# Splitting the scan's first weight blocks inside attention's last units

## Chip, cores and metric

One core of one Trainium2 chip (trn2). The metric is the device time of one launch in microseconds (us): the median of several runs, and beside it one profiled execution from which all rows below come.

## What is computed

One layer of a hybrid backbone on 1024 latent and 128 context tokens (width 1024): a half-step SwiGLU FFN, then a mixing layer, then a second half-step FFN, each with its residual and layer norm. The mixing layer has one input projection, whose columns go to a bidirectional gated linear recurrence (HGRN2, 4 heads of 128) and to grouped attention (8 query heads, 2 kv heads of 64), and one output projection over both.

```
hq, hi, hff, hfb, hgate, aq, ak, av = split_in(h @ w_in)
q = silu(hq); v = hi                                  # scan: per head, 128 columns each
f = lb + (1 - lb) * sigmoid(hf)                       # one gate for each direction
o_f, s_f = hgrn2_scan(q, 1 - f, log(f), v, s0)        # forward, and backward on flipped tokens
o = rms_norm(o_f + o_b, norm_g) * silu(hgate)
o_att = block_attention(q_a, k_all, v_all)            # softmax over cached and latent keys
y = concatenate([o, o_att]) @ w_out
```

## The kernel before

Products run on TensorE (PE in the rows) as three fp16 products of a high and a low part ("hi", "lo") of both factors. A weight block is loaded as fp32 (`scan_raw`), its largest magnitude is found (`largest`, a reduction on VectorE, DVE in the rows), spread over the partitions by a matmul with the identity (`spread_max`, line 117), turned into a power of two (`power_of_two`, line 110), and the block is split: the high half on ScalarE (ACT), `raw * scale` to fp16, and then the low half on VectorE, `raw * scale - hi`.

The program's parts end and begin with all engines together. The part of interest ends with attention (class `Attention`) and the next one is the scan (`hgrn_phase`).

**Attention** goes through 18 units, u = 0 to 17: a tile of 128 queries by one kv head. Units 0 to 15 are latent and have ten key tiles; units 16 and 17 are context and have one. Each engine has its own order written out by hand (`tensor`, `scalar`, `vector`, `pool`). In a unit TensorE turns the tiles of the exponentials (`turn(u, n)`, line 1179), ScalarE copies the high part (`probs_hi`, line 1274), VectorE subtracts for the low part (`probs_lo`, line 1355), and TensorE multiplies by the values (`values(u, n)`, line 1191). Two PSUM banks are taken in turn by these tiles (`bank_of`): a turn waits for the low part of the tile two places before it. Scores of the next unit are laid between (`main`, `tails`, line 1136), their minimum on VectorE (`least`, line 1343) and the exponential on ScalarE (`exponents`, line 1259). At a unit's end ScalarE copies the lower half of the output (`low_half`, line 1287), VectorE adds it to the upper (`add_halves`, line 1374), and GpSimd (POOL) multiplies by the inverse sums; `values(u + 1, 0)` waits for that addition, as the output has one bank. In VectorE's list `add_halves(u - 1)` stands behind `probs_lo(u, 3)`, and `probs_lo(u - 1, 9)` is the first entry of unit u.

The scan's first head has five weight blocks: V (0), F1 (1), F0 (2), Q (3), G (4). They are loaded during attention, the last two after the query rows have been rotated in unit 13. Their maxima, one instruction for each block (`next_weight_max`), stand at the end of units 12, 13, 14, 16 and 17 on VectorE.

**The scan** starts with five spreading matmuls (line 2886) and a wait for `ready` on TensorE; GpSimd raises `ready` when it has made the masks and constants. VectorE reduces the spread maxima and makes the scales (`power`, lines 3248 and 3250), then ScalarE splits V, F0, Q, F1 (`split`, line 3070), VectorE follows (line 3236), and TensorE projects: 9 units of V (line 2903), then 3 each of F0, Q and F1 (line 2906), in two output banks that ScalarE empties (`evacuate`, lines 3057 and 3061). Then `scan_head(0)` begins. The counters `w_scale`, `w_hi` and `w_lo` count scales and split halves, `left` the emptied banks. The next head's weights are loaded by SP into `scan_raw` as each block's split is done.

Of the kernel before, what the change touches and what calls it, by code (L numbers as in the profile page):

```python
# [16 lines left out]
ALU = mybir.AluOpType  # L17
ACT = mybir.ActivationFunctionType
# [6 lines left out]
P = 128  # L25
# [91 lines left out]
def spread_max(nc, K, out, column):  # L117

    return nc.tensor.matmul(out, column.broadcast_to([P, P]), K.ident[:], start=True, stop=True)  # L119
# [902 lines left out]
class Attention:  # L1022
# [10 lines left out]
    def __init__(self, K, nc, banks, qkv, ring_at):  # L1033
# [22 lines left out]
            sem(n) for n in ("scores", "score_tails", "score_min", "exp", "inverse"))  # L1056
        self.pv, self.low_out, self.added, self.scaled = sem("pv"), sem("low_copied"), sem("o_added"), sem("o_scaled")
        self.next_in, self.next_late, self.next_max = sem("scan_w_loaded"), sem("scan_w_late"), sem("scan_w_max")
        self.tiles = [len(self.keys(u)) for u in range(self.NU)]
# [97 lines left out]
    def tails(self, pe, u, pair):  # L1157
# [8 lines left out]
        self.scores(u, 2 * pair + 1, 1280, 0, 256).then_inc(self.s_tail, 1)  # L1166

    def tensor(self, pe):

# [37 lines left out]
        for u in range(NU):  # L1207
# [9 lines left out]
            turn(u, 4)  # L1217
            turn(u, 5)
            tails(pe, u + 1, 1)
            values(u, 0)  # L1220
# [41 lines left out]
    def scalar(self, act):  # L1262
# [34 lines left out]
        for u in range(NU):  # L1297
# [14 lines left out]
            self.exponents(act, u + 2, 0)  # L1312
            probs_hi(u + 1, 1)
            low_half(u)

    def keys_lo(self, dve, kv, b):
# [28 lines left out]
    def vector(self, dve):  # L1345
# [37 lines left out]
        for u in range(NU):  # L1383
# [18 lines left out]
            if u in (12, 13, 14):  # L1402
                next_weight_max(u - 12)
            elif u in (16, 17):
                next_weight_max(u - 13)
        add_halves(NU - 1)
# [1243 lines left out]
def hgrn_phase(nc, K, place, banks):  # L2650

    with ExitStack() as ctx:
        sem = lambda n: K.semaphore(f"scan_{n}")
        raw, rmax = K.scan_raw, K.scan_rmax
        W = [[place(f"scan_w_{s}_{x}", [P, KT, P], F16) for x in ("hi", "lo")] for s in range(5)]
        wmax, wq = place("scan_w_max", [P, 5]), place("scan_w_unit", [P, 5])
        ws, winv = ([place(f"scan_w_{n}_{i}", [P, 5]) for i in range(2)] for n in ("scale", "inverse"))
        spread = place("scan_w_max_spread", [P, 5 * P])
# [36 lines left out]
        mix_parts = ((0, 2, 3), (1, 4), (5, 6, 7))  # L2695
        first_max, w_turned = K.wide[3][:, 0:5 * P], sem("first_w_max_spread")
        w_max, w_stored, w_spread, w_scale = sem("w_max"), sem("w_max_stored"), sem("w_max_loaded"), sem("w_scaled")
# [186 lines left out]
        def _(pe):  # L2884
            for b in range(NBLK):
                last = nc.tensor.matmul(first_max[:, b * P:(b + 1) * P], rmax[:, b:b + 1].broadcast_to([P, P]), K.ident[:],
                                        start=True, stop=True)
            last.then_inc(w_turned, 1)
            pe.wait_ge(ready, 1)

# [141 lines left out]
            for b in (F0, Q_, F1):  # L3032
                project(0, b, 0, 1, 2)
            for h in range(HGH):
                scan_head(h)
# [3 lines left out]
        def _(act):  # L3039
            act.sem_inc(left, FREE)  # L3040
            act.wait_ge(lbs, 1)
            for d in range(2):
# [21 lines left out]
            def split(n, b):  # L3064
                if n >= HGH:
                    return
                act.wait_ge(w_scale, 1 if n == 0 else 2 * n + (b == G_))
                if n:
                    act.wait_ge(acc_p, ring_at[n - 1, b, COUNT[b] - 1] + 1)
                nc.scalar.activation(W[b][0][:], raw[:, b], ACT.Copy, scale=ws[n % 2][:, b:b + 1]).then_inc(w_hi, 1)  # L3070
# [134 lines left out]

            split(0, V_)
            split(0, F0)
            split(0, Q_)
            split(0, F1)
            evacuate(0, V_, *range(NT))  # L3210
            split(0, G_)
            evacuate(0, F0, 0, 1, 2)
# [14 lines left out]
        def _(dve):  # L3227
# [211 lines left out]

            dve.wait_ge(w_turned, 1)  # L3440
            power(0, 0, NBLK, first_max.rearrange("p (j q) -> p j q", q=P))
            dve.wait_ge(lbs, 2)
            split(0, V_)
            link(nc.vector.tensor_scalar(lb[:, 2], lb[:, 1], -1.0, None, ALU.mult))
            columns(0)
            split(0, F0)
            split(0, Q_)
            split(0, F1)
            row_max(1, 0, V_, F0, Q_, F1).then_inc(w_max, 1)
            split(0, G_)  # L3450
            row_max(1, 1, G_).then_inc(w_max, 1)
            weight_scale(1, 0)
            gates(0, 0)
            split(1, V_)
# [36 lines left out]
def program(nc, K):  # L3491
# [19 lines left out]
    K.mix_raw = [nc.alloc_sbuf_tensor_at(f"mixout_w_raw_{k}", [P, D], F32, offset=SCAN_RAW_AT + 4096 * k if k < 5 else mix_at + 4096 * (0, 2, 3)[k - 5])  # L3511
                 for k in range(KT)]
    K.mix_omax, K.mix_wmax, K.mix_wq, K.mix_ws = (K.cols[:, C_BMOD + i * KT:C_BMOD + (i + 1) * KT] for i in range(4))
    with ExitStack() as ctx:
        psum = ctx.enter_context(nc.psum_tensor("psum", [P, 4096], F32))
        K.score_banks = psum[:, 0:2560]
        K.wide = [psum[:, 1024 * i:1024 * (i + 1)] for i in range(4)]
        banks = [psum[:, 512 * i:512 * (i + 1)] for i in range(8)]
# [49 lines left out]
```

## Time and profile before

| | us |
|---|---|
| median of 3 runs | 2629.99 (2628.56 to 2631.22) |
| profiled execution | 2627.32 |
| its span, first to last instruction | 2625.6 |
| TensorE busy | 2451.6 (93%) |
| VectorE busy | 1925.7 (73%) |
| ScalarE busy | 827.6 (32%) |
| GpSimd busy | 186.5 (7%) |
| granted TensorE clock, mean | 0.97 |

A busy share is an average over the span. What a change in one stage is worth is read in that stage, from the timelines of its engines: which instruction waits for which, and what stands in line behind it. In a timeline each row has the start in us, the duration in us, the engine, the line, the operation with what it writes and reads, the number of such instructions in a row (x4; the duration then goes from the first start to the last end), and in brackets the idle time before it with what ended it. Consecutive instructions of one engine overlap by about 0.1 us. The granted clock is 1 at the full clock (2.4 GHz) and 0.5 at half of it.

### The profile page before, as it was taken

What the parts mean: (1) busy time and instruction counts of PE and PEld (TensorE: products, weight loads), DVE (VectorE), ACT (ScalarE), POOL (GpSimd) and SP (SyncE); (2) the same over time, 40 slices, a digit from 0 to 9 for tenths busy, and PEclk for the clock granted to TensorE, in tenths of its full rate; (3) what the DMA queues carried; (4) which work ended last, traced back from release to release, by engine and by line L of the source; (5) the groups of instructions that cost most, each with busy time, mean ns of one, the idle gap of its engine ahead of it and who ended that gap; (6) DMA issues with size and microseconds to landing.
All of it is one profiled execution on the core that took longest, in us unless ns stands there. A gap on an engine that the chain in (4) does not pass through costs nothing. (4 is left out here: it accounts for less than half of the span.)

```text
span 2625.6 us, 38449 instructions
## 1 busy us (share of the span) xinstructions
PE 2451.6 (93%) x15508; PEld 1500.0 (57%) x15508; DVE 1925.7 (73%) x2867; ACT 827.6 (32%) x1313; POOL 186.5 (7%) x220
## 2 busy tenths in 40 slices
PE   7999999999999787999799889899899999999987
PEld 2555555555555466777576666545455555555543
DVE  4687777789576766888648658798877676677687
ACT  2411111111121345777644454623222121122220
POOL 0000000000000022222200000311000000000002
PEclk9999999999999889999899999899999999999998
DMA  8133322331212111000120111231211111111001
GB/s 329 49 113 97 97 83 94 97 113 62 67 36 85 63 37 27 1 1 1 31 67 15 42 45 37 69 102 49 65 48 48 48 33 47 48 48 38 26 25 65
DMA packets 151085, 160.55 MB, mean 61 GB/s; under 512 B 11767, under 2 KB 128403, under 8 KB 149922
## 3 DMA queue, kind: packets, MB, share of 16 engines
q1 hardware_dynamic: 150946, 158.61, 19.1%
q8 instruction: 98, 1.61, 0.3%
q14 instruction: 41, 0.34, 0.0%
HBM read 148.47 MB, written 10.12 MB: 60 GB/s over the span
## 5 line engine op out<-in xcount | busy, mean ns | idle before, releaser
L2010 PE MATMUL psum<-act_hi,ffn_win_hi 128*128 128x384 f16 x2064 | 675.2, 327 | 4.8 <-DVE ffn_win_lo L2334 2.4
L2010 PE MATMUL psum<-act_lo,ffn_win_hi 128*128 128x384 f16 x2064 | 674.8, 327 | 0.0
L2010 PE MATMUL psum<-act_hi,ffn_win_lo 128*128 128x384 f16 x2064 | 674.7, 327 | 0.0
L2210 ACT ACTIVATE ffn_silu<-psum,ffn_win_inverse 128x384 f32<-128x384 f32 x132 | 76.3, 578 | 1061.5 <-PE psum L2010 1057.8
L2402 DVE SCALAR_TENSOR_TENSOR Y<-psum,ffn_h_unit,Y 128x512 f32<-128x512 f32 x324 | 239.8, 749 | 108.2 <-PE psum L2055 106.2
L2055 PE MATMUL psum<-ffn_wout_hi,ffn_h_hi 128*128 128x512 f16 x720 | 278.1, 386 | 7.5 <-issue 5.3
L2010 PEld LDWEIGHTS psum<-act_hi,ffn_win_hi 128*128 128x128 f16 x2064 | 202.5, 98 | 139.1 <-DVE ffn_win_lo L2334 2.8
L2010 PEld LDWEIGHTS psum<-act_hi,ffn_win_lo 128*128 128x128 f16 x2064 | 202.5, 98 | 134.7 <-issue 2.0
L2010 PEld LDWEIGHTS psum<-act_lo,ffn_win_hi 128*128 128x128 f16 x2064 | 202.5, 98 | 133.9 <-issue 1.5
L2055 PE MATMUL psum<-ffn_wout_lo,ffn_h_hi 128*128 128x512 f16 x720 | 277.7, 386 | 0.0
L2055 PE MATMUL psum<-ffn_wout_hi,ffn_h_lo 128*128 128x512 f16 x720 | 277.2, 385 | 0.0
L2367 DVE SCALAR_TENSOR_TENSOR ffn_h_even<-psum,ffn_win_inverse,ffn_silu 128x384 f32<-128x384 f32 x72 | 44.2, 614 | 123.5 <-ACT ffn_silu L2210 123.3
L2055 PEld LDWEIGHTS psum<-ffn_wout_hi,ffn_h_hi 128*128 128x128 f16 x720 | 71.7, 100 | 97.3 <-issue 10.9
L2906 PE MATMUL psum<-act_hi,scan_w_hi 128*128 128x384 f16 x384 | 125.4, 326 | 0.0
L2906 PE MATMUL psum<-act_lo,scan_w_hi 128*128 128x384 f16 x384 | 125.2, 326 | 0.0
L2906 PE MATMUL psum<-act_hi,scan_w_lo 128*128 128x384 f16 x384 | 125.2, 326 | 0.0
L2190 ACT ACTIVATE ffn_win_hi<-ffn_win_raw,ffn_win_scale 128x2048 f16<-128x2048 f32 x44 | 87.7, 1994 | 115.9 <-DVE ffn_win_inverse L2328 90.0
L429 DVE SCALAR_TENSOR_TENSOR mod_sums<-w_mod,silu_cond,mod_sums 128x1024 f32<-128x1024 f32 x98 | 122.8, 1277 | 0.0
L2055 PEld LDWEIGHTS psum<-ffn_wout_hi,ffn_h_lo 128*128 128x128 f16 x720 | 71.5, 99 | 88.1 <-issue 5.7
L1343 DVE TENSOR_REDUCE score_min<-psum 128x1 f32<-128x1280 f32 (+1 forms) x72 | 97.5, 1354 | 33.1 <-PE psum L1136 22.2
L1355 DVE TENSOR_TENSOR probsT_lo<-psum,probsT_hi 128x512 fp32r<-128x512 f32 x162 | 105.5, 683 | 19.7 <-ACT probsT_hi L1274 19.5
L2055 PEld LDWEIGHTS psum<-ffn_wout_lo,ffn_h_hi 128*128 128x128 f16 x720 | 71.6, 99 | 83.3 <-issue 4.6
(379 smaller groups left out, 4298.3 us busy)
## 6 DMA issues: line engine op xcount, KB each, us to landing
ffn_win_raw<-in_w_in SPq DMA_DIRECT2D x88, 512.0 KB, 5.1
w_mod<-in_w_mod SPq DMA_DIRECT2D x36, 1024.0 KB, 5.0
ffn_wout_raw<-in_w_out SPq DMA_DIRECT2D x44, 512.0 KB, 4.1
scan_w_raw<-in_w_mix SPq DMA_DIRECT2D x20, 512.0 KB, 5.3
x_after<-Y SPq DMA_DIRECT2D x9, 512.0 KB, 2.6
mixout_residual<-x_after SPq DMA_DIRECT2D x9, 512.0 KB, 3.5
Y<-in_x_sample SPq DMA_DIRECT2D x8, 512.0 KB, 11.6
ffn_residual<-in_x_sample SPq DMA_DIRECT2D x8, 512.0 KB, 3.3
```

The lines of the kernel that those rows point to most:

```text
L429: ins = nc.vector.scalar_tensor_tensor(acc, w, factor, acc, ALU.mult, ALU.add)
L1343: self.nc.vector.tensor_reduce(self.low[:, u % 2, s:s + 1], self.score_view(u, s), AX_X, ALU.min).then_inc(self.s_min, 1)
L1355: nc.vector.tensor_tensor(self.pt[g % self.NPT][1][:], self.T[i % 2], self.pt[g % self.NPT][0][:].bitcast(F32), ALU.subtract).then_inc(sel ...
L2010: last = nc.tensor.matmul(bank[:, 0:CH], win[b][w][:, half, k, :], K.A[a][:, k, c * CH:(c + 1) * CH], start=(n == 0), stop=(n == 3 * KT - 1))
L2055: last = nc.tensor.matmul(py[m % 3], h[a][:, b, t * P:(t + 1) * P], wout[w][:, b, 0 if mod else int(t == CTX_T), half * 512:(half + 1) * 512],
L2190: nc.scalar.activation(win[par][0][:], wraw[par][:], ACT.Copy, scale=ws[:, par:par + 1]).then_inc(in_hi, 1)
L2210: nc.scalar.activation(sa[s][:], pa[s][:, 0:CH], ACT.Silu, scale=winv[:, b:b + 1]).then_inc(silu, 1)
L2367: nc.vector.scalar_tensor_tensor(dst, pu[s][:, 0:CH], winv[:, b:b + 1], sa[s][:], ALU.mult, ALU.mult).then_inc(hprod, 1)
L2402: ins = nc.vector.scalar_tensor_tensor(dst, py[m % 3], hq[:], dst, ALU.mult, ALU.add)
L2906: last = nc.tensor.matmul(proj[u % 2][:, 0:CH], w[x][:, k, :], K.A[y][:, k, i * CH:(i + 1) * CH], start=(m == 0), stop=(m == 3 * KT - 1))
```

## The change

The five maxima are all found by the end of unit 14 (three stand there now). In unit 15, behind `turn(15, 5)`, TensorE spreads them; at the unit's end VectorE makes the scales and the low half of block V, ScalarE its high half ahead of `low_half(15)`. At the end of unit 16 ScalarE makes the high halves of F0, Q and F1 behind `low_half(16)`, VectorE the low halves. The halves lie where the scan has them, over the query rows, which are used up by then; the spread maxima lie in score banks that the context units leave free. In the scan TensorE begins with the projections and waits for `ready` behind the first 18 of them, VectorE waits for `ready` ahead of its first gates, and the counts of scales and split halves are raised at the start by what is done already; only G is still split there, on ScalarE ahead of the first evacuation.

```diff
+    def spread_weights(self, pe):
+        K = self.K
+        pe.wait_ge(self.next_max, 5)
+        pe.wait_ge(self.ex, NKV * CTX_T * self.HPK)
+        for b in range(5):
+            last = spread_max(self.nc, K, K.first_spread[:, b * P:(b + 1) * P], K.scan_rmax[:, b:b + 1])
+        last.then_inc(self.next_spread, 1)
+
+    def next_weights_hi(self, act, *blocks):
+        K = self.K
+        for b in blocks:
+            act.wait_ge(self.qkv.q_steps, self.qkv.ROPE * NT)
+            act.wait_ge(self.next_scale, 1)
+            self.nc.scalar.activation(K.scan_W[b][0][:], K.scan_raw[:, b], ACT.Copy, scale=K.first_ws[:, b:b + 1]).then_inc(self.next_hi, 1)
+
+    def next_weights_lo(self, dve, n, b):
+        K = self.K
+        dve.wait_ge(self.next_hi, n + 1)
+        self.nc.vector.scalar_tensor_tensor(K.scan_W[b][1][:], K.scan_raw[:, b], K.first_ws[:, b:b + 1], K.scan_W[b][0][:],
+                                            ALU.mult, ALU.subtract).then_inc(self.next_lo, 1)
+
+    def next_weights_scale(self, dve):
+        K, nc, link = self.K, self.nc, Chain(dve, self.next_chain)
+        dve.wait_ge(self.next_spread, 1)
+        link(nc.vector.tensor_reduce(K.first_wmax, K.first_spread.rearrange("p (j q) -> p j q", q=P), AX_X, ALU.max))
+        power_of_two(nc, link, K.first_wmax, K.first_wq, K.first_ws)
+        nc.vector.tensor_scalar(K.first_winv, K.first_wq, K.unit_a[:, 1:2], None, ALU.mult).then_inc(self.next_scale, 1)
...
@@ Attention.tensor, in unit u
             turn(u, 5)
+            if u == NU - 3:
+                self.spread_weights(pe)
             tails(pe, u + 1, 1)
             values(u, 0)
@@ Attention.scalar, end of unit u
             probs_hi(u + 1, 1)
+            if u == NU - 3:
+                self.next_weights_hi(act, 0)
             low_half(u)
+            if u == NU - 2:
+                self.next_weights_hi(act, 2, 3, 1)
@@ Attention.vector, end of unit u
             self.least(dve, u + 2, 0)
             if u in (12, 13, 14):
                 next_weight_max(u - 12)
-            elif u in (16, 17):
-                next_weight_max(u - 13)
+                if u == 14:
+                    next_weight_max(3)
+                    next_weight_max(4)
+            if u == NU - 3:
+                self.next_weights_scale(dve)
+                self.next_weights_lo(dve, 0, 0)
+            elif u == NU - 2:
+                for n, b in ((1, 2), (2, 3), (3, 1)):
+                    self.next_weights_lo(dve, n, b)
         add_halves(NU - 1)
@@ hgrn_phase, tensor
-            for b in range(NBLK):
-                last = nc.tensor.matmul(first_max[:, b * P:(b + 1) * P], rmax[:, b:b + 1].broadcast_to([P, P]), K.ident[:],
-                                        start=True, stop=True)
-            last.then_inc(w_turned, 1)
-            pe.wait_ge(ready, 1)
...
             for b in (F0, Q_, F1):
                 project(0, b, 0, 1, 2)
+            pe.wait_ge(ready, 1)
             for h in range(HGH):
                 scan_head(h)
@@ hgrn_phase, scalar
             act.sem_inc(left, FREE)
+            act.sem_inc(w_hi, 4)
             act.wait_ge(lbs, 1)
...
-                if n:
+                if n and (n, b) != (1, V_):
                     act.wait_ge(acc_p, ring_at[n - 1, b, COUNT[b] - 1] + 1)
...
-            split(0, V_)
-            split(0, F0)
-            split(0, Q_)
-            split(0, F1)
+            split(0, G_)
             evacuate(0, V_, *range(NT))
-            split(0, G_)
             evacuate(0, F0, 0, 1, 2)
@@ hgrn_phase, vector
-            dve.wait_ge(w_turned, 1)
-            power(0, 0, NBLK, first_max.rearrange("p (j q) -> p j q", q=P))
+            dve.sem_inc(w_scale, 1)
+            dve.sem_inc(w_lo, 4)
             dve.wait_ge(lbs, 2)
-            split(0, V_)
             link(nc.vector.tensor_scalar(lb[:, 2], lb[:, 1], -1.0, None, ALU.mult))
             columns(0)
-            split(0, F0)
-            split(0, Q_)
-            split(0, F1)
             row_max(1, 0, V_, F0, Q_, F1).then_inc(w_max, 1)
             split(0, G_)
             row_max(1, 1, G_).then_inc(w_max, 1)
             weight_scale(1, 0)
+            dve.wait_ge(ready, 1)
             gates(0, 0)
```

## Rows read from the trace of the kernel before

**Rows 1.** Stretches: length, busy time (count) of each engine, granted clock, DMA share, GB/s

```profile
1290.00:1300.00 10.00, 2.84 (x13) 1.50 (x10) 4.55 (x7) 3.38 (x7) 3.44 (x5) 0.68 0.00 0
1300.00:1307.70 7.70, 2.48 (x10) 2.23 (x11) 2.98 (x7) 4.45 (x8) 3.08 (x12) 0.50 0.07 19
1307.70:1320.00 12.30, 12.29 (x196) 12.30 (x197) 4.92 (x10) 4.17 (x9) 0.00 (x0) 0.88 0.65 173
1320.00:1350.00 30.00, 30.00 (x202) 18.56 (x200) 15.18 (x22) 14.85 (x18) 0.00 (x0) 1.00 0.19 47
```

**Rows 2.** Timeline of PE, end of attention to first projection: start, duration, instruction, idle before

```profile
1294.33 1.05 PE L1199 MATMUL psum<-ident,prob_sum_inverse 128*64 128x128 f32 x4
1300.73 2.48 PE L2886 MATMUL psum<-ident,act_units 128*128 128x128 f32 x10 [5.35 <-PEq L3487]
1307.71 0.26 PE L2903 MATMUL psum<-scan_w_hi,act_hi 128*128 128x128 f16 x1 [4.50 <-issue]
```

**Rows 3.** Timeline of DVE, start of the scan

```profile
1303.24 0.83 DVE L3248 TENSOR_REDUCE scan_w_max<-psum 128x5 f32<-128x640 f32 x1 [5.93 <-PE psum L2886]
...
1306.32 1.28 DVE L3236 SCALAR_TENSOR_TENSOR scan_w_lo<-scan_w_raw,scan_w_scale,scan_w_hi 128x1024 f16<-128x1024 f32 x1 [1.33 <-ACT scan_w_hi L3070]
...
1308.97 3.67 DVE L3236 SCALAR_TENSOR_TENSOR scan_w_lo<-scan_w_raw,scan_w_scale,scan_w_hi 128x1024 f16<-128x1024 f32 x3 [0.16 <-DVE head_cols L3265]
```

**Rows 4.** Timeline of ACT, start of the scan

```profile
1300.76 1.28 ACT L3043 ACT_TABLE_LOAD   x1 [4.16 <-PEq L3487]
...
1305.03 4.27 ACT L3070 ACTIVATE scan_w_hi<-scan_w_raw,scan_w_scale 128x1024 f16<-128x1024 f32 x4 [2.48 <-DVE scan_w_inverse L3250]
1310.46 0.37 ACT L3057 ACTIVATE scan_v<-psum,scan_w_inverse 128x128 f32<-128x128 f32 x1 [1.17 <-PE psum L2903]
```

**Rows 5.** Timeline of DVE, attention's units 14 to 17

```profile
1271.12 1.21 DVE L124 TENSOR_REDUCE act_units<-scan_w_raw 128x1 f32<-128x1024 f32 x1
1272.24 1.28 DVE L1355 TENSOR_TENSOR probsT_lo<-psum,probsT_hi 128x512 fp32r<-128x512 f32 x2
1274.53 0.69 DVE L1355 TENSOR_TENSOR probsT_lo<-psum,probsT_hi 128x512 fp32r<-128x512 f32 x1 [1.01 <-ACT probsT_hi L1274]
...
1284.44 0.29 DVE L1343 TENSOR_REDUCE score_min<-psum 128x1 f32<-128x128 f32 x1 [0.27 <-PE psum L1136]
1285.53 1.45 DVE L1355 TENSOR_TENSOR probsT_lo<-psum,probsT_hi 128x512 fp32r<-128x512 f32 x2 [0.80 <-ACT probsT_hi L1274]
...
1290.77 1.21 DVE L124 TENSOR_REDUCE act_units<-scan_w_raw 128x1 f32<-128x1024 f32 x1
1292.02 0.69 DVE L1355 TENSOR_TENSOR probsT_lo<-psum,probsT_hi 128x512 fp32r<-128x512 f32 x1
...
1293.23 1.20 DVE L124 TENSOR_REDUCE act_units<-scan_w_raw 128x1 f32<-128x1024 f32 x1
1296.63 0.68 DVE L1374 TENSOR_TENSOR pv_sum<-psum,pv_low_half 64x512 f32<-64x512 f32 x1 [2.20 <-ACT pv_low_half L1287]
```

**Rows 6.** Timeline of PE, attention's units 15 to 17

```profile
1273.27 0.60 PE L1179 MATMUL psum<-ident,probs 128*128 128x128 f32 x4
...
1278.03 0.47 PE L1191 MATMUL psum<-probsT_hi,v_hi_lo 128*128 128x512 f32 x1
...
1286.84 0.39 PE L1191 MATMUL psum<-probsT_hi,v_hi_lo 128*128 128x512 f32 x1
...
1293.45 0.65 PE L1191 MATMUL psum<-probsT_hi,v_hi_lo 128*128 128x512 f32 x1 [2.10 <-DVE pv_sum L1374]
```

**Rows 7.** Timeline of PE, three spreading matmuls (six instructions) and the next

```profile
739.62 0.83 PE L119 MATMUL psum<-ident,qkv_w_row_max 128*128 128x128 f32 x6
740.29 0.38 PE L2055 MATMUL psum<-ffn_wout_hi,ffn_h_hi 128*128 128x512 f16 x1
```

**Rows 8.** Timeline of ACT, exponent of unit 17 and low half of unit 16

```profile
1286.40 0.20 ACT L1259 ACTIVATION_READ_ACCUMULATOR probs<-psum,score_min 128x1 f32 x1
...
1292.01 0.58 ACT L1287 COPY pv_low_half<-psum 64x512 f32<-64x512 f32 x1
```

More of the change, by code:

```diff
@@ L1057, in __init__ @@
         self.pv, self.low_out, self.added, self.scaled = sem("pv"), sem("low_copied"), sem("o_added"), sem("o_scaled")
+        self.next_spread, self.next_scale, self.next_hi, self.next_lo, self.next_chain = (
+            sem(n) for n in ("scan_w_spread", "scan_w_scaled", "scan_w_hi", "scan_w_lo", "scan_w_chain"))
         self.next_in, self.next_late, self.next_max = sem("scan_w_loaded"), sem("scan_w_late"), sem("scan_w_max")
@@ L2654, in hgrn_phase @@
         raw, rmax = K.scan_raw, K.scan_rmax
-        W = [[place(f"scan_w_{s}_{x}", [P, KT, P], F16) for x in ("hi", "lo")] for s in range(5)]
+        W = K.scan_W
+        place.at += 5 * 4096
         wmax, wq = place("scan_w_max", [P, 5]), place("scan_w_unit", [P, 5])
-        ws, winv = ([place(f"scan_w_{n}_{i}", [P, 5]) for i in range(2)] for n in ("scale", "inverse"))
+        ws, winv = ([first, place(f"scan_w_{n}", [P, 5])] for n, first in (("scale", K.first_ws), ("inverse", K.first_winv)))
         spread = place("scan_w_max_spread", [P, 5 * P])
@@ L2695, in hgrn_phase @@
         mix_parts = ((0, 2, 3), (1, 4), (5, 6, 7))
-        first_max, w_turned = K.wide[3][:, 0:5 * P], sem("first_w_max_spread")
         w_max, w_stored, w_spread, w_scale = sem("w_max"), sem("w_max_stored"), sem("w_max_loaded"), sem("w_scaled")
@@ L3512, in program @@
                  for k in range(KT)]
+    K.scan_W = [[nc.alloc_sbuf_tensor_at(f"scan_w_{b}_{x}", [P, KT, P], F16, offset=mix_at + 4096 * b + 2048 * i)
+                 for i, x in enumerate(("hi", "lo"))] for b in range(5)]
+    K.first_wq, K.first_ws, K.first_winv = (K.cols[:, C_BMOD + 56 + 5 * i:C_BMOD + 61 + 5 * i] for i in range(3))
+    K.first_wmax = K.cols[:, C_C:C_C + 5]
     K.mix_omax, K.mix_wmax, K.mix_wq, K.mix_ws = (K.cols[:, C_BMOD + i * KT:C_BMOD + (i + 1) * KT] for i in range(4))
@@ L3516, in program @@
         K.score_banks = psum[:, 0:2560]
+        K.first_spread = psum[:, 512:512 + 5 * P]
         K.wide = [psum[:, 1024 * i:1024 * (i + 1)] for i in range(4)]
```

## Prediction, made before the changed kernel was run

> **What bounds the kernel now.** I read the profile page first (TensorE is busy 93% of the span, and the span's fortieths show no stage where it is far from that), then the busy times by stretch around the place that the change touches, then the timelines of TensorE, VectorE and ScalarE there. From 1307.7 us on TensorE is busy without a hole, 12.29 of 12.30 us and then 30.00 of 30.00 [rows 1]: the first head's projections are bound by TensorE, so a later start of the first one moves all that follows. Ahead of it is a hole: 2.84 us busy in 1290 to 1300 and 2.48 in 1300 to 1307.7 [rows 1]. It has two halves. Up to 1300.73 attention's last two units run, the context units 16 and 17, with one key tile each: a chain of short steps from engine to engine, on which nobody is busy half the time. Then the scan's block starts (both blocks end and begin with all engines together), and from 1300.73 to the first projection at 1307.71, 6.98 us, TensorE only spreads five maxima and waits [rows 2]: reduction and power of two on VectorE from 1303.24 [rows 3], the high half of block V on ScalarE from 1305.03 [rows 4], its low half on VectorE from 1306.32 [rows 3]. The other three blocks' high halves, and their low halves from 1308.97 for 3.67 us, lie beside the first projections and cost nothing [rows 3, 4].
>
> **What is removed.** In the new kernel TensorE's first instruction of the scan is a projection; `ready` is moved behind the first 18, and the weight counts are raised at once. So the 6.98 us between the two starts go. This is the whole gain. ScalarE's load of the sigmoid table (1.28 us), its four sigmoids and the split of block G (4.27 / 4 = 1.07) now stand ahead of its first evacuation, some 3 us in all (estimated). The first unit is there 2.75 us after the first projection [rows 2, 4] (1307.71 to 1310.46), and two output banks give another unit's time, so I cost them at nothing; without that cover they would cost those 3 us. The loads for head 1 are queued earlier on SP, as they need not wait for splits any more; what they feed is used long after TensorE's projections, so nothing is gained.
>
> **What is added, in the order of time.** All of it lies in attention's last units, on in-order engines, ahead of steps that the chain needs. I replay it with the durations of the trace.
>
> (a) *Two more maxima at the end of unit 14.* A maximum takes 1.12 us from start to start (1271.12 to 1272.24) [rows 5]. In units 16 and 17 they stood in holes: the one at 1290.77 ends as the tile it precedes arrives (1292.02), the one at 1293.23 has two microseconds of idle time behind it [rows 5]. In unit 14 they stand before `probs_lo(14, 9)`, now at 1272.24 + 2.24 = 1274.48. TensorE's turn of the next tile, `turn(15, 1)` at 1273.27 [rows 6], needs that tile's bank: 1274.48 + 0.69 [rows 5] + 0.1 for the signal (as from VectorE's first low half, 1306.32 + 1.28, to the projection at 1307.71) [rows 2, 3] = 1275.27. That is 2.00 us later. VectorE's next step waited 1.01 us for ScalarE, which waited for this very turn [rows 5], so the delay runs on: **+2.00**. The least it can be is 0, if the later waits swallowed it, the most 2.24.
>
> (b) *Five spreading matmuls in unit 15,* behind `turn(15, 5)`. They wait for nothing, as the maxima lie behind VectorE's work that TensorE already waited for. `values(15, 0)` starts directly behind that turn, at 1278.03 [rows 6]. At the full clock six such instructions take 739.62 to 740.29, 0.112 each [rows 7]; ten (the page counts two to a matmul) take **+1.12**. At the half clock they took 2.48 [rows 2], the upper bound; zero if TensorE had slack there, which the row does not show.
>
> (c) *Scale, one high half and one low half at the end of unit 15.* `least(17, 0)` ends at 1284.73 [rows 5]. From the start of the reduction to that of the high half 1.79 us went by (1303.24 to 1305.03) [rows 3, 4], which makes 1286.5; ScalarE is free from its exponent at 1286.51 (the end of the row less the overlap of a tenth that instructions in a row show) [rows 8]. VectorE's low half began 1.29 us after the high half (1305.03 to 1306.32), so 1287.80, and holds it to 1289.00 (spacing of the three: (3.67 - 1.28) / 2 = 1.20) [rows 3]. Only then come `probs_lo(15, 9)` and `(16, 0)`, before at 1285.53 [rows 5]. Queued behind them on VectorE are unit 16's minima and `add_halves(15)`; TensorE waits with `values(15, 9)`: 1289.00 + 0.69 + 0.1 = 1289.79 in place of 1286.84 [rows 6]. **+2.95**, on top of (a) and (b).
>
> (d) *Three high and three low halves at the end of unit 16.* ScalarE makes them behind `low_half(16)` at 1292.01 [rows 8]: the first starts at 1292.59, VectorE's low halves 1.29 later, at 1293.88, and go on for 3 x 1.20 = 3.60 us, to 1297.48 (ScalarE, at 1.07 a block, is ahead of them). In VectorE's order they stand ahead of unit 17's `probs_lo(17, 0)` (1292.02) and `add_halves(16)` behind it [rows 5], for which TensorE's `values(17, 0)` at 1293.45 waits [rows 6], and behind that the whole rest of the chain. 1297.48 - 1292.02: **+5.46**. This is the dearest term: three of the four blocks were free where they stood, beside the projections. It would be 0 if they stood behind `add_halves(16)`; they don't.
>
> Sum: 2.00 + 1.12 + 2.95 + 5.46 = 11.53 added, 6.98 removed, **+4.55**.
>
> (e) *TensorE's clock.* After the waits of units 16 and 17 the granted clock falls to half (mean 0.68 in 1290 to 1300, then 0.50) [rows 1], and a value pair that starts with 0.47 us at 1278.03 starts with 0.65 at 1293.45 [rows 6]. Term (c) puts a wait of 2.95 us into unit 16, which ran at full clock. If the clock falls there, the three TensorE steps of its chain (`values(15, 9)`, `values(16, 0)` with the score behind it, `turn(17, 0)`) take some 0.4 us more each: 0 to 1.3 us, estimated; I take half, +0.65. The projections start at the half clock in either kernel (0.88 in 1307.7 to 1320) [rows 1], so that costs nothing new. The Trainium skill (TensorE: Matmul & The Clock Gate, HAM oscillation — how this bites in real kernels) speaks against this change: idle gaps of TensorE between short bursts bring it back to the throttled rate, and the price is paid with each gap. By that the sum would stand at its upper end, +5.85; if the trace of after keeps full clock to the end of unit 16, at +4.55. No row of before shows which.
>
> Forecast: +4.55 + 0.65 = +5.2 us. On the profiled execution (span 2625.6, 2627.32 in all) that is 2632.5; it ran 2.7 us under the median of the runs, 2629.99. A difference carries over to the median: **2635.2 us**.
>
> **Rivals.** *Delays swallowed.* Units 15 and 16 have waits on VectorE (1.01 us before 1274.53, 0.80 before 1285.53) [rows 5] that may take up (a) and part of (c), since chains that I took for one could run side by side. For it: these waits exist. Against: each is a wait for a step that itself stands behind the delayed one. Without (a) and a third of (c), without the clock: 4.55 - 2.00 - 0.98 = +1.57, 2631.6.
>
> *The holes hide the splits* (the other side). VectorE is busy 4.55 of 10 us in 1290 to 1300, ScalarE 3.38 [rows 1]; were (c) and (d) to run in those holes, with only (b) exposed, the time would be 2629.99 - 6.98 + 1.12 = 2624.1. The point of decision is where `probs_lo(17, 0)` and `add_halves(16)` stand: the scan's start must come under 1.7 us later than before for a gain of 0.2%, and (d) alone is three times that. For it: holes big enough. Against: engines take their instructions in order, and VectorE's big holes, 2.20 us before 1296.63 and 5.93 before 1303.24 [rows 3, 5], lie behind those steps.
>
> *The clock falls early and rises late.* All of (e), and the projections need twice as long as the 2.6 to 3 us that they took to reach the full clock: at half speed another 1.5 us. 4.55 + 1.3 + 1.5 = +7.35, 2637.3.
>
> *The scan does not start with a projection:* one of the raised counts comes late or ScalarE holds the output banks through table load and split; of the 3 us above one may show, +6.2, 2636.2. I count it with the one above.
>
> **How the numbers follow.** About what a measurement of this kernel can tell from no change is 0.2%, 5.3 us: faster is under 2624.7, slower over 2635.3. Forecast 0.55 (its own range 2633.5 to 2636.9, a little under half of it over the line); late clock or late start 0.20, all slower; swallowed 0.18, all within; hidden splits 0.07, nearly all faster. So slower 0.25 + 0.20 = 0.45, faster 0.06, the rest, 0.49, within. The range reaches from the swallowed case's low side, 2629.5, to 2639, beyond the late clock's value, and leaves out the hidden splits and the tails.
>
> **What would show it.** Right: from the last maximum of unit 14 to the scan's first instruction the time grows from 29.6 us to about 41, with VectorE's three low halves in a row ahead of `probs_lo(17, 0)` and TensorE idle before `values(17, 0)` for over 7 us where it was 2.1; the first projection is the scan's first matmul. Each term is the shift of one row: `turn(15, 1)`, `turn(15, 6)`, `values(15, 9)`, `values(17, 0)`. Behind the first projection both traces should run alike. Wrong: if that stretch grows by less than 7 us, the order on VectorE is not what I read; if the scan itself becomes shorter, work taken from its start was on a chain that I did not see.

## The result, and the profile after

| | us |
|---|---|
| before, median of 20 runs | 2630.51 (2628.12 to 2632.13) |
| after, median of 20 runs | 2636.07 (2630.3 to 2646.87) |
| ratio, with its 95% interval | 1.0025 [1.0015, 1.0035] |
| profiled execution before / after | 2627.32 / 2633.93 |
| span before / after | 2625.6 / 2632.2 |
| mean granted clock before / after | 0.970 / 0.967 |

The change costs 5.6 us by the medians (forecast 5.2) and 6.6 by the profiled executions. To see where, I cut the span in five stages: A up to attention's first low half of the query rows, B from there to ScalarE's first instruction of the scan, C to the first F0 projection, D to the last state of the scan, E to the end. The change touches the end of B and the start of C. Busy times by stretch, TensorE alone (stretch, length, busy and count, granted clock, DMA share, GB/s), of before:

```profile
988.30:1302.10 313.80, 272.65 (x1655) 0.97 0.04 10
1302.10:1321.20 19.10, 14.60 (x223) 0.78 0.43 116
1321.20:1689.80 368.60, 327.63 (x3320) 0.95 0.12 34
```

and of after:

```profile
0.00:988.40 988.40, 939.57 (x5355) 0.97 0.29 94
988.40:1315.00 326.60, 277.06 (x1670) 0.95 0.04 9
1315.00:1327.70 12.70, 12.70 (x209) 0.90 0.68 174
1327.70:1696.60 368.90, 327.88 (x3320) 0.94 0.12 34
1696.60:2632.20 935.60, 897.45 (x4963) 0.98 0.17 53
```

B is 12.8 us longer, C 6.4 shorter, the other three together 0.2 longer. In C, TensorE now has no hole at all (12.70 busy of 12.70): what the change was to remove at the scan's start is gone. It is paid for twice over ahead of it. VectorE's timeline of after, units 14 to 17 (columns as in [rows 5], which these lines answer to; all stages up to here are 0.16 us later than before):

```profile
1271.28 3.46 DVE L124 TENSOR_REDUCE act_units<-scan_w_raw 128x1 f32<-128x1024 f32 x3
1274.65 1.28 DVE L1395 TENSOR_TENSOR probsT_lo<-psum,probsT_hi 128x512 fp32r<-128x512 f32 x2
...
1283.82 1.29 DVE L1395 TENSOR_TENSOR probsT_lo<-psum,probsT_hi 128x512 fp32r<-128x512 f32 x2 [1.61 <-ACT probsT_hi L1310]
...
1291.18 1.28 DVE L1191 SCALAR_TENSOR_TENSOR scan_w_lo<-scan_w_raw,param_cols,scan_w_hi 128x1024 f16<-128x1024 f32 x1 [1.30 <-ACT scan_w_hi L1185]
1292.39 1.28 DVE L1395 TENSOR_TENSOR probsT_lo<-psum,probsT_hi 128x512 fp32r<-128x512 f32 x2
...
1294.52 0.68 DVE L1414 TENSOR_TENSOR pv_sum<-psum,pv_low_half 64x512 f32<-64x512 f32 x1
...
1297.72 0.18 DVE L1402 RECIPROCAL prob_sum_inverse<-prob_sums 128x4 f32<-128x4 f32 x1 [0.52 <-ACT probs L1295]
1301.18 3.67 DVE L1191 SCALAR_TENSOR_TENSOR scan_w_lo<-scan_w_raw,param_cols,scan_w_hi 128x1024 f16<-128x1024 f32 x3 [3.29 <-ACT scan_w_hi L1185]
1304.77 0.68 DVE L1395 TENSOR_TENSOR probsT_lo<-psum,probsT_hi 128x512 fp32r<-128x512 f32 x1
1305.37 0.67 DVE L1414 TENSOR_TENSOR pv_sum<-psum,pv_low_half 64x512 f32<-64x512 f32 x1
```

The three low halves (1301.18, 3.67 us) stand ahead of `probs_lo(17, 0)` at 1304.77 and `add_halves(16)` at 1305.37. VectorE is idle 3.29 us before them, waiting for ScalarE's high half, while `probs_lo(17, 0)`, whose data are there from 1299.49 on, waits in line behind. TensorE's timeline of after ([rows 6] and [rows 2] of before):

```profile
1275.39 0.66 PE L1213 MATMUL psum<-ident,probs 128*128 128x128 f32 x4 [1.80 <-DVE probsT_lo L1395]
...
1280.49 1.28 PE L119 MATMUL psum<-ident,act_units 128*128 128x128 f32 x10
1281.53 0.48 PE L1225 MATMUL psum<-probsT_hi,v_hi_lo 128*128 128x512 f32 x1
...
1293.12 0.50 PE L1225 MATMUL psum<-probsT_hi,v_hi_lo 128*128 128x512 f32 x1 [2.60 <-DVE probsT_lo L1395]
...
1306.19 0.77 PE L1225 MATMUL psum<-probsT_hi,v_hi_lo 128*128 128x512 f32 x1 [7.34 <-DVE pv_sum L1414]
...
1313.86 0.29 PE L2945 MATMUL psum<-scan_w_hi,act_hi 128*128 128x128 f16 x1 [5.62 <-DVEq L3481]
```

Three waits, 1.80, 2.60 and 7.34 us, each for a VectorE step with work of the split queued ahead of it (maxima, a low half, three low halves), against none, none and 2.10 before [rows 6]. The scan's first TensorE instruction is a projection, 0.28 us after GpSimd's first (1313.58):

```profile
1313.58 0.20 POOL L2890 MEMSET zero_state<- 128x128 f32 x1 [1.65 <-POOLq L3524]
```

### The profile page after: what moved, and what is told of

The parts are those of the page before. It is cut to its first block and busy times, and to the rows that moved or that the text cites. A ratio compares the mean times of both kernels' runs of the same rounds, so it can differ in the third digit from the quotient of the medians.

```text
span 2632.2 us, 38456 instructions
## 1 busy us (share of the span) xinstructions
PE 2454.7 (93%) x15508; PEld 1501.7 (57%) x15508; DVE 1925.9 (73%) x2867; ACT 828.0 (31%) x1313; POOL 186.8 (7%) x220
## 3 DMA queue, kind: packets, MB, share of 16 engines
q8 instruction: 98, 1.61, 0.3%
```

## The experiments

The theory: B grows by the sum of the four terms, each set by what is queued on VectorE or TensorE ahead of a step that the chain needs, and TensorE's clock adds to it. The rivals: the delays are swallowed in part; the splits would be free at another place; the difference comes from the clock or the loads behind the scan's start. Since the stages that a kernel does not touch turned out to vary by several microseconds, each experiment is read by stage first. Differences of the profiled executions to that of before, in us; each ratio is to runs of before that were taken along with the experiment, whose medians are 2630.07 to 2630.51:

| | A | B | C | D | E | median (runs) | ratio to before [95%] |
|---|---|---|---|---|---|---|---|
| before itself | 988.3 | 313.8 | 19.1 | 368.6 | 935.8 | 2630.51 (20) | |
| after | +0.1 | +12.8 | -6.4 | +0.3 | -0.2 | 2636.07 (20) | 1.0025 [1.0015, 1.0035] |
| lo_behind_add | -2.9 | +8.0 | -6.1 | -1.6 | +4.8 | 2633.09 (11) | 1.001 [1.0001, 1.0019] |
| small_max | +2.9 | +10.8 | -5.4 | +3.7 | +2.3 | 2640.96 (6) | 1.0035 [1.0023, 1.0047] |
| v_only | +1.0 | +8.4 | -6.0 | +3.1 | +0.4 | 2633.83 (11) | 1.0013 [1.0004, 1.0022] |
| v_in_holes | +2.5 | +0.5 | -5.5 | +3.7 | +2.3 | 2628.31 (11) | 0.999 [0.9981, 0.9999] |
| kept_busy | +3.4 | +11.4 | -7.8 | 0.0 | -0.3 | 2632.75 (11) | 1.0009 [1.0, 1.0017] |
| holes_busy | -0.9 | +0.4 | -6.7 | +2.3 | -0.3 | 2625.8 (12) | 0.9983 [0.9971, 0.9995] |
| before_look | +1.4 | -0.2 | +0.2 | +0.1 | +0.1 | one run | |
| after_look | +1.0 | +12.7 | -6.4 | +0.3 | -0.3 | one run | |
| after_look2 | +4.5 | +12.2 | -6.0 | +3.0 | +0.3 | one run | |
| after_look3 | -0.9 | +12.0 | -6.4 | +0.3 | -0.2 | one run | |

**lo_behind_add: term (d) by its place.** The three low halves go behind `add_halves(16)`.

```diff
-            elif u == NU - 2:
+            elif u == NU - 1:
                 for n, b in ((1, 2), (2, 3), (3, 1)):
```

> The changed kernel with one thing moved: on VectorE the three low halves of F0, Q and F1 stand behind add_halves(16), in unit 17, in place of ahead of probs_lo(17, 0). Order theory (term d is a wait in line): probs_lo(17, 0) starts about 5.2 us earlier after unit 16's inverse than in the changed kernel, the low halves lie in VectorE's wait of 3.45 us before add_halves(17) and stick out by some 0.4 us, so the scan starts 4.8 us earlier and the median falls from 2636.1 to about 2631.3. Rival (the delays of the last units are swallowed and the cost comes from the scan's start, from its clock or the loads there): under 1.5 us of change, 2634.6 or more. Side question: the changed kernel's times spread from 2630 to 2647; if the burst of four weight loads at the scan's start makes that, it stays here, where the loads are as in the changed kernel.

VectorE's timeline of this kernel:

```profile
1293.84 0.18 DVE L1402 RECIPROCAL prob_sum_inverse<-prob_sums 128x4 f32<-128x4 f32 x1 [0.52 <-ACT probs L1295]
1295.64 0.69 DVE L1395 TENSOR_TENSOR probsT_lo<-psum,probsT_hi 128x512 fp32r<-128x512 f32 x1 [1.62 <-ACT probsT_hi L1310]
1296.25 0.68 DVE L1414 TENSOR_TENSOR pv_sum<-psum,pv_low_half 64x512 f32<-64x512 f32 x1
1297.30 4.44 DVE L1191 SCALAR_TENSOR_TENSOR scan_w_lo<-scan_w_raw,param_cols,scan_w_hi 128x1024 f16<-128x1024 f32 x3 [0.37 <-ACT scan_w_hi L1185]
```

`probs_lo(17, 0)` comes 1.80 us after unit 17's inverse (1293.84 to 1295.64); in after it was 7.05 (1297.72 to 1304.77). B is 4.8 us shorter than in after. So the dearest term comes from the order on VectorE. But B is still 8.0 over before: the other terms are not a shadow of this one. The median fell by 3.0, to 2633.09, between what the theory (2631.3) and the rival (2634.6) expected. The stages that the edit does not touch moved as much: in the profiled execution A and D are 4.5 us shorter than in before, E 4.8 longer.

**small_max: term (a).** The maxima of Q and G take 8 columns each.

```diff
-            largest(nc, K.scan_rmax[:, b:b + 1], K.scan_raw[:, b].rearrange("p k n -> p (k n)")).then_inc(self.next_max, 1)
+            part = K.scan_raw[:, b].rearrange("p k n -> p (k n)")
+            largest(nc, K.scan_rmax[:, b:b + 1], part if b < 3 else part[:, 0:8]).then_inc(self.next_max, 1)
```

> The changed kernel with the two maxima that were moved into unit 14 taken over 8 columns of 1024 (so the scales of Q and G come from a part of the block; the rest of the work is all there). Order theory (term a): turn(15, 1) comes about 2.0 us earlier, and with TensorE's wait there gone its clock does not fall in unit 15, another 0.3 us; the median falls by 2.0 to 2.4, to about 2633.9. Rival (unit 15's waits swallow the delay): turn(15, 6) and the scan's start come less than 0.7 us earlier, 2635.4 or more. The spread of the times stays if the loads at the scan's start make it.

Its maxima on VectorE and `turn(15, 1)` on TensorE:

```profile
1274.03 1.34 DVE L124 TENSOR_REDUCE act_units<-scan_w_raw 128x1 f32<-128x1024 f32 x3
```

```profile
1276.19 0.60 PE L1213 MATMUL psum<-ident,probs 128*128 128x128 f32 x4
```

The turn stands 2.16 us behind the start of the maxima, as in before (1271.12 to 1273.27, 2.15) and not 4.11 as in after; TensorE does not wait there, the clock stays at 1.00 in unit 15, and B is 2.0 us shorter. From the start of the maxima to `least(17, 0)` at the end of unit 15 it is 2.5 us less (1274.03 to 1288.22, in after 1271.28 to 1287.96), the 2.0 and 0.5 that the clock had cost; unit 16 gives 0.5 back, as the clock falls earlier in it. The delay of (a) is not swallowed by later waits. The median says the opposite, 4.9 us more than after: A, D and E of its profiled execution are 8.9 us longer than before's. By the whole time alone this run would have refuted a term that its stage confirms.

**v_only: blocks F0, Q and F1 back in the scan.** Only V is split early.

```diff
-            if u == NU - 2:
-                self.next_weights_hi(act, 2, 3, 1)
...
-            elif u == NU - 2:
-                for n, b in ((1, 2), (2, 3), (3, 1)):
-                    self.next_weights_lo(dve, n, b)
...
-            act.sem_inc(w_hi, 4)
+            act.sem_inc(w_hi, 1)
...
-            dve.sem_inc(w_lo, 4)
+            dve.sem_inc(w_lo, 1)
```

(ScalarE splits F0 and Q ahead of the first three evacuations, F1 and G between the next; VectorE all but G behind `columns(0)`.)

> The changed kernel with only block V split in attention (units 14 and 15 as they are); F0, Q and F1 are split in the scan again, beside the projections of V, and the next head's loads wait for these splits again. Order theory: term d (5.25 us by the two traces) and the clock behind it go, the gain of the scan's start stays: 2636.1 less 5.2, 2630.9, no more than 1 us from the kernel before. Rival (splits in the last units are hidden, the scan's start pays): no change, or slower if the splits beside the projections hold ScalarE's evacuation. If the burst of four loads at the scan's start makes the times spread to 2647, the spread here is that of the kernel before, some 4 us.

C keeps its gain, -6.0: beside the projections these splits are free. B drops by 4.4 rather than by the whole of (d), as VectorE waits longer in unit 15 here:

```profile
1286.18 1.29 DVE L1393 TENSOR_TENSOR probsT_lo<-psum,probsT_hi 128x512 fp32r<-128x512 f32 x2 [2.83 <-ACT probsT_hi L1310]
```

In after VectorE waited 1.61 us at this place (1283.82); the clock fell for longer in this execution (0.50 over 1278 to 1284). D is 3.1 longer, which I had not expected, and the median misses the expectation by 2.9 us. The work put back is not needed for such a D: after_look2, the kernel after once more, has +3.0.

**v_in_holes: the other side.** As v_only, but nothing ahead of a step that the chain needs: the maxima of Q and G one by one behind units 15 and 16, the spread behind unit 17's first turn, V's high half behind `low_half(17)` and its low half behind `add_halves(17)`.

```diff
-            if u == NU - 3:
-                self.spread_weights(pe)
...
             turn(u + 1, 0)
+            if u == NU - 2:
+                self.spread_weights(pe)
...
-                if u == 14:
-                    next_weight_max(3)
-                    next_weight_max(4)
+            elif u in (NU - 3, NU - 2):
+                next_weight_max(u - 12)
-            if u == NU - 3:
+            if u == NU - 1:
                 self.next_weights_scale(dve)
-                self.next_weights_lo(dve, 0, 0)
         add_halves(NU - 1)
+        self.next_weights_lo(dve, 0, 0)
```

> Only V is split ahead of the scan, and every added step stands where its engine waits: the fourth and fifth maximum at the end of units 15 and 16, the spreading matmuls behind turn(17, 0), the scale behind add_halves(16), V's high half behind low_half(17), its low half behind add_halves(17). Order theory: the added steps cost 0.3 to 1 us, the 6.7 us ahead of the first projection still go, so about 2624.5, 6 us under the kernel before. Rival (the gain of the scan's start is given back later, or the clock at its start is worse): 2628 or more. The spread of the times is that of the kernel before if the burst of loads makes it, as the loads wait for splits here.

B is 0.5 us longer than before, C 5.5 shorter. So in these two stages the early split is worth 5 us where it stands in real holes. TensorE's timeline of this kernel:

```profile
1294.43 1.38 PE L119 MATMUL psum<-ident,act_units 128*128 128x128 f32 x10 [0.68 <-DVE act_units L124]
1295.85 0.47 PE L1225 MATMUL psum<-probsT_hi,v_hi_lo 128*128 128x512 f32 x1
...
1303.91 0.29 PE L2939 MATMUL psum<-scan_w_hi,act_hi 128*128 128x128 f16 x1 [6.91 <-DVEq L3480]
```

The ten spreading instructions now lie in a wait that TensorE had anyway. The whole time shows less of it: the median is 2628.31, 1.9 us under its own before, where 2624.5 was expected and the rival stood at 2628 or more. In the profiled execution, the slowest of the eleven, A, D and E are 8.5 us longer; how much of that comes without any edit is told below.

**kept_busy: the clock by itself.** The changed kernel with matmuls that nothing reads in the waits of units 15 to 17.

```diff
+        def keep_busy(n):
+            for _ in range(n):
+                nc.tensor.matmul(self.S5[:, 2048:2560], self.qT[1][0][:, 0:P], self.ks[0][:, 0:512], start=True, stop=True)
...
+            if u in (NU - 3, NU - 2):
+                keep_busy((6, 9)[u - NU + 3])
             turn(u, 1)
...
             inverse_rows(u)
+            if u == NU - 1:
+                keep_busy(12)
...
             turn(u + 1, 0)
+            if u == NU - 2:
+                keep_busy(20)
```

> The changed kernel with extra matmuls of 512 columns into an unused bank, which nothing reads, in TensorE's waits: 6 ahead of turn(15, 1), 9 ahead of values(15, 9), 20 behind turn(17, 0), 12 behind inverse_rows(17), each 0.23 us at the full clock and so shorter than the wait. Theory (term e: TensorE's clock falls in these waits and adds to the sum of terms a to d): the granted clock stays at 1 from unit 15 to the end of attention, the way from attention's first step to the scan's start falls from 12.8 us over the kernel before to about 11, near the 11.5 of the terms alone, less in unit 17, where the clock was low before too. Rival (the clock costs nothing on this chain, as TensorE waits anyway): no change, or longer by what the extra matmuls stick out. The median falls by 1 to 3 us if the scan behind it is the same.

TensorE by stretch, after first (units 15 and 16), then kept_busy (the same units, unit 17, and the projections):

```profile
1275.00:1276.00 1.00, 0.61 (x5) 1.00 0.00 0
1277.00:1278.00 1.00, 1.00 (x6) 0.50 0.00 0
1292.00:1294.00 2.00, 0.88 (x5) 0.93 0.00 0
1294.00:1296.00 2.00, 1.26 (x5) 0.50 0.00 0
```

```profile
1276.00:1282.00 6.00, 4.94 (x29) 1.00 0.00 0
1290.00:1294.00 4.00, 3.80 (x24) 1.00 0.00 0
1294.00:1300.00 6.00, 3.98 (x21) 1.00 0.00 0
1306.00:1312.00 6.00, 3.97 (x14) 0.72 0.00 0
1312.00:1320.00 8.00, 5.29 (x75) 1.00 0.34 92
```

In after the clock falls behind the 1.80 us wait of unit 15 and again behind the 2.60 us wait of unit 16; with the waits filled it stays at 1.00 there. It does not stay so to the end of attention, as I had expected: in unit 17 it falls for a while (0.72), and it is full again at the projections. How much of this is the filling's doing, the other executions of after tell. All four fall to half behind the 2.60 us wait of unit 16 and start the projections at half clock. But the fall in unit 15 is in two of them alone; in after_look2 and then after_look3 the stretch behind the same wait (1.81 and 1.79 us) runs at the full clock:

```profile
1281.00:1282.00 1.00, 0.68 (x6) 1.00 0.00 0
1275.70:1276.70 1.00, 0.69 (x8) 1.00 0.00 0
```

So the one traced execution of kept_busy shows the filling to keep the clock in unit 16 and at the projections, while unit 15 may have kept it without. B is 11.4 us over before, near the forecast's four terms without the clock (11.53), and C 1.4 shorter again, as the projections begin at the full clock. Together that is 2.8 us less than in after (2.0 to 2.8 less than in its four executions). The medians against their own befores fit, +2.7 in place of +5.6, though their intervals overlap.

**holes_busy: v_in_holes with the last wait filled.**

```diff
             inverse_rows(u)
+            if u == NU - 1:
+                keep_busy(16)
```

> v_in_holes with 16 extra matmuls (which nothing reads) behind inverse_rows(17), 3.7 us at the full clock, which TensorE waits out anyway. Theory: the idle time ahead of the first projection falls from 6.8 to 3.1 us, so the clock is still full at the first projection in some executions or rises sooner; 0 to 1.5 us faster than v_in_holes, 2627 to 2628. Rival (it falls anyway): no change.

```profile
1293.20 3.88 PE L1238 MATMUL psum<-k_stack,qT_hi 128*128 128x512 f32 x16
1300.41 0.23 PE L2945 MATMUL psum<-scan_w_hi,act_hi 128*128 128x128 f16 x1 [3.33 <-DVEq L3486]
```

The first line of its TensorE timeline is the filling, the second the first projection, 0.23 us where v_in_holes had 0.29. C is 1.2 us shorter than in v_in_holes, B unchanged. With 2625.8 us, a ratio of 0.9983 [0.9971, 0.9995], it is the fastest of all, ahead of both kernels. That median lies between two groups, six runs from 2618.0 to 2624.0 and six from 2627.6 to 2631.2. So of the 2.5 us under v_in_holes (0 to 1.5 were expected) only the 1.2 in C are shown to be the filling's.

**Unchanged kernels again.** One more execution of before and three of after, to see what varies without any edit.

> The kernel before once more, for the same question. Theory: stage times differ from the first trace by up to some us where TensorE's clock falls, in the scan and behind it, while attention's last four units agree to 0.5 us. Rival: all stages agree to 0.5 us, so that differences of several us in the scan of the other kernels come from their own edits.

> The changed kernel once more, for the cause of its spread (2630 to 2647). Theory: the falls of TensorE's clock come at other points and last longer or shorter in each execution, also in stages that the change does not touch; attention's start to the scan's start is again 12 to 13.5 us longer than before, and what differs from the first trace lies in the stages at half clock. Rival (the loads in a burst at the scan's start disturb some executions): the difference lies at the scan's start, or in waits for DMA.

> The changed kernel a third time, to meet an execution from the upper part of its spread (six of twenty above 2641). Theory: such an execution has attention and the scan's start as before (12.5 to 13.5 us longer, 5.5 to 6.5 shorter) and loses its time in the untouched stages at half clock: 2 to 4 us each ahead of attention, in the scan behind its first projections and behind it, as in small_max. Rival: it loses the time in attention's last units or at the scan's start.

> The changed kernel a fourth time; the same question and the same expectations as for after_look2.

B and C are the same within 0.8 us in all four executions of after; A moved by up to 5.4 us and D by up to 2.7. Both ranges lie whole between after_look2 and after_look3, which ran on one chip. A stretch of the scan, 185 us into D in both, TensorE's row in before and then in after_look2:

```profile
1506.20:1526.20 20.00, 14.25 (x124) 0.91 0.12 34
```

```profile
1516.90:1536.90 20.00, 14.24 (x113) 0.83 0.12 34
```

The granted clock differs, 0.91 against 0.83, with the same loads, and 113 instructions run in place of 124. Added up from the trace's clock record, TensorE spends 38 to 41 us of D at half clock where D is 0 to +0.3, 47 where it is +3.0 to +3.7, and 32 in lo_behind_add, the shortest. A goes the same way, from 51 us at half clock where it is -2.9 (lo_behind_add) to 68 where it is +4.5 (after_look2).

What the half clock falls on counts as well as its length. holes_busy has 41 us of it in D, as after has, and a D that is 2.3 longer; 1.1 of that is lost in a stretch of 3 us, 135 us into D (before, then holes_busy):

```profile
1456.20:1459.20 3.00, 2.98 (x30) 0.70 0.11 32
```

```profile
1448.90:1451.90 3.00, 1.62 (x16) 0.52 0.01 5
```

And of the longer E of small_max, v_in_holes and lo_behind_add, 2.6 to 2.9 us arise in one stretch, 199 us into E, where these three alone are at half clock (before, then v_in_holes):

```profile
1888.80:1895.70 6.90, 5.75 (x27) 1.00 0.00 0
```

```profile
1890.00:1896.90 6.90, 5.43 (x13) 0.51 0.00 0
```

So the untouched stages differ by where TensorE's clock falls. One rival is not needed any more: that the longer D of v_only and v_in_holes is due to when head 1's loads are issued, since after_look2 has it with the loads of after. Three things stay open: what puts the falls where they are, and whether an edit ahead of them has a part in it (no unchanged kernel here had the longer E); why runs of after spread over 17 us and those of before over 4 (5 and 7 in further sets of 28 and 23); and whether v_only's longer D is in every one of its executions.

## Why the prediction was right

It held by its own steps, with one term too small in the profiled execution. Shifts from before to after, less the 0.16 us:

| step | row | forecast | measured |
|---|---|---|---|
| (a) two maxima | `turn(15, 1)`, 1273.27 to 1275.39 | +2.00 | +1.96 |
| (b) spreading | 1280.49 to 1281.53 | +1.12 | +1.04, of which 0.85 are added |
| (c) scale and V | `add_halves(15)`, 1288.11 to 1294.52, less what came before | +2.95 | +2.89 |
| (d) three low halves | `probs_lo(17, 0)`, 1292.02 to 1304.77, less what came before | +5.46 | +5.25 |
| scan start | first projection behind GpSimd's first, 7.02 to 0.28 | -6.98 | -6.74 |
| (e) clock in units 15, 16 | `values(15, 0)`, unit 17's inverse, `low_half(16)` | +0.65 | +1.6 |

- **What bounds it.** Right. From 1271.28, where the three maxima start, to the first projection at 1313.86 there are 42.6 us (29.6 before, forecast about 41), TensorE waits 7.34 us before `values(17, 0)`, and what ran beside the projections for nothing costs its full price ahead of them. v_only shows the reverse: put back there, it costs next to nothing again (C is 0.4 us longer than in after).
- **The chain.** That each wait on VectorE passes a delay on, and swallows nothing, was argued from single rows; small_max (2.5 us up to the end of unit 15, B -2.0) and lo_behind_add (B -4.8, and -4.0 to -4.7 against the later executions of after) show it. The rival of swallowed delays is out: B in kept_busy, at full clock through units 15 and 16, is 11.4 over before.
- **The holes.** I gave that rival little chance because of where the steps stand in VectorE's order. v_in_holes shows both halves of it: the holes are big enough (B +0.5), and the change does not use them.
- **The clock,** the term that was mis-sized. I allowed one fall, in unit 16, and between 0 and 1.3 us. In the profiled execution there were two: the clock fell also behind the 1.80 us wait that (a) makes in unit 15, which I had kept at full clock. With (b) adding 0.85 us at full clock (`turn(15, 5)` to `values(15, 0)` takes 0.68 in before and 1.53 in kept_busy), unit 15 lost 0.5 us to it, and unit 16 1.1 (0.64 to the inverse of unit 17, 0.45 more to `low_half(16)`): 1.6, over my upper end. after_look has the same. In after_look2 and after_look3, where unit 15 keeps the full clock, the term is 1.1, inside my range, and B is 0.6 and 0.8 shorter. The rule of the Trainium skill that I weighed (TensorE: Matmul & The Clock Gate, HAM oscillation — how this bites in real kernels), that the price is paid with each gap, agrees with the trace of after at both gaps, and with those of after_look2 and after_look3 at the second alone. A further 0.4 us went between the first projection and F0 (13.4 us before, 13.84 after): the half clock lasts 3.7 us into the projections, where it was 2.9. So the rival of a clock that falls early and rises late came true in part: 2.0 us over the sum without the clock, where it had 2.8.
- **Sum.** By the rows 1.96 + 0.85 + 0.5 + 2.89 + 1.1 + 5.25 + 0.1 (up to GpSimd's start) - 6.74 + 0.4 = +6.3, and 6.6 on the spans. Against the forecast, terms (a) to (d) are 0.6 us smaller, the gain is 0.2 smaller, and the clock costs 1.4 more, so that the errors cancel in part. The medians say +5.6, nearer to my 5.2 than the mechanism deserves, and that is luck: untouched stages move by more than that difference. The loads queued earlier and ScalarE's three microseconds ahead of its first evacuation cost nothing, as forecast: TensorE has no hole in C.

## What to carry to other kernels

Work that runs beside a stretch bound by TensorE is free there; moved ahead into a chain of short steps from engine to engine it costs its full length, and on in-order engines what counts is which steps stand behind it in line, not how idle the engine is. Look for the holes behind the last step that the chain needs, as in v_in_holes, and price each new wait of TensorE with the clock that it may lose behind it. Where a change is worth a few tenths of a per cent, compare the stages that it touches before the whole times.

## What the runs showed of the hardware

VectorE and GpSimd slow each other. In v_in_holes the low half of V runs beside GpSimd's two products, VectorE first, then GpSimd, whose spans are rough:

```profile
1299.73 1.67 DVE L1191 SCALAR_TENSOR_TENSOR scan_w_lo<-scan_w_raw,param_cols,scan_w_hi 128x1024 f16<-128x1024 f32 x1 [0.37 <-ACT scan_w_hi L1185]
```

```profile
1299.59 2.38 POOL L1469 TENSOR_TENSOR mix_out_T<-pv_sum,inverse_rows 64x256 f32<-64x256 f32 x2 [2.22 <-DVE pv_sum L1412]
```

The low half takes 1.67 us instead of 1.28 [rows 3], the pair on GpSimd 2.38 instead of the 1.51 that it took in before:

```profile
1297.55 1.51 POOL L1428 TENSOR_TENSOR mix_out_T<-pv_sum,inverse_rows 64x256 f32<-64x256 f32 x2 [2.58 <-DVE pv_sum L1374]
```

In lo_behind_add the three low halves take 4.44, beside a pair of GpSimd's that takes 2.40; in after the three took 3.67 while GpSimd was idle. The Trainium skill (GPSIMD Engine Reference, Specifications) says that GpSimd shares its SBUF interfaces with VectorE and names VectorE instructions with two SBUF inputs as a case of contention. The low half has two such inputs, and these rows agree.

TensorE's clock fell to half behind a wait of 2.60 us in all four executions of after, and behind one of 1.80 us in two of them. With matmuls that nothing reads laid into the waits it stayed full where it had been half: in unit 16 and at the projections in kept_busy, and at the projections in holes_busy. And the same kernel, executed twice on one chip (after_look2 and after_look3), differs by 5.4 us in A and 2.7 in D, where the change has no part; what differs there is where and for how long the clock is at half.
